# Stick-breaking attention: scores with queries on partitions, the sum over later keys as a reversed scan, and a projection split of two and six blocks

## The chip, the cores and the metric

The kernel runs on one core of one Trainium2 chip. The metric is the time on the device in microseconds for one execution, lower is better. All matrix work is in float32, and the inputs and outputs live in HBM.

## What is computed

One decoder layer, for a prompt of 1024 tokens and for 8 sample tokens with a paged past of 4096 keys each:

```
shift, scale, gate = split(silu(c) @ w_ada + b_ada, 3)
h = rmsnorm(x, g_pre) * (1 + scale) + shift
hc, bc, cc, gc, q, k, v, ga = split(h @ w_in)            # eight parts of 512 columns
ya = rmsnorm(bc * conv3(cc * hc), g_conv) * silu(gc)
yb = rmsnorm(attend(q, k, v), g_attn) * silu(ga)
y  = x + gate * rmsnorm(concat(ya, yb) @ w_out, g_post)

# attend, 8 heads of 64, strictly causal (key s < query t):
z = q.k / sqrt(64) + b_h
log_keep = log_sigmoid(-z) where s < t, else 0
after    = sum of log_keep over the later keys s' with s < s' < t
a = exp(log_sigmoid(z) + after) where s < t, else 0
o = a @ v
```

So each weight needs a sum of log(1+exp(z)) over all later keys of its query. Writing softplus(z) for that logarithm, the log weight is z minus the sum of softplus over the key itself and the later keys.

## The kernel before, in words

The program is written engine by engine, with semaphores between the engines; the order on each engine is the order of the code. There are four groups of two heads. Each group walks 32 slots (`SLOTS`), and the same slots carry three kinds of work:

- **Decode.** In each slot SyncE loads two pages of the K cache into `kring` (four buffers), GpSimd multiplies them with the query (`prod`, L483, two buffers), and VectorE reduces the product in the next slot (`reduce_pair`, L949). GpSimd's product of slot t waits until the reduction of product t-2 is done. V pages are multiplied by TensorE in eight quads for each sequence (`value_quad`).
- **Projection.** TensorE multiplies `hT` with the weights of the group in chunks of 344 columns, eight blocks of 128 rows to a chunk (`project`). A float32 matmul shows as two instructions in the trace. In slots 8 to 31 an attention unit u = t - 8 and half a chunk (four blocks) share a slot.
- **Prompt attention.** A unit of `UNITS` is (c, i, h): half c of the queries (512 columns), key block i (128 keys, on the partitions), head h. Both heads of a key block make a pair, an even and an odd unit. A unit is 128 to 512 columns wide; 24 units make a group.

One unit goes like this. TensorE computes both heads' scores in the even slot (`scores`) into one of three PSUM banks `Z`, and a matmul with a bf16 mask hides the unseen keys of a diagonal block. VectorE adds the bias and clamps (L867), ScalarE takes Exp and Ln (`sp`), VectorE takes the maximum with the raw score (L873). The result is split for the fp32r matmuls: ScalarE writes `sp_hi`, VectorE `sp_lo` (L885). VectorE keeps a running sum `later` over the key blocks already done (`add_later`, L970 and L972), ScalarE and GpSimd split that into `later_hi` and `later_lo` (L490). TensorE adds the suffix sums to the scores in PSUM (`suffix`): one triangular matmul each on `sp_hi` and `sp_lo`, one matmul with minus ones each on `later_hi` and `later_lo`. ScalarE's Exp of the bank gives the weights `av`, and TensorE multiplies them with the values (`outputs`), the head pair side by side on the output partitions. `scores(u)` comes after `outputs(u - 4)` and a V quad in the even slot, and `suffix(u - 1)` stands between two blocks and two blocks of the projection in each slot.

Of the kernel before, what the change touches and what calls it, by code (L numbers as in the profile page):

```python
# [71 lines left out]
RUPD = [u for u, (c, i, h) in enumerate(UNITS) if i > 0]  # L72
# [5 lines left out]


def first_col(u):  # L80

    c, i, h = UNITS[u]
    return max(0, P * (i - 4 * c))
# [10 lines left out]
def stick_breaking_mixer(nc, x_prompt, x_sample, c_prompt, c_sample, cache_k, cache_v, state_conv,  # L94
# [4 lines left out]
    with ctx:  # L99
# [26 lines left out]
        sp_hi = sb("sp_hi", [P, 2, QC], F32R)  # L126
        sp_lo = sb("sp_lo", [P, 2, QC], F32R)
        av = sb("av", [P, 4, QC])
        later = sb("later", [P, 2, QC])
        later_hi = sb("later_hi", [P, QC], F32R)  # L130
        later_lo = sb("later_lo", [P, QC], F32R)
# [44 lines left out]
        Z, OB, PJB, DB, MB = 0, 3, 4, 6, 7  # L176
# [24 lines left out]
        ln_done = sem("ln_done"); sp_ready = sem("sp_ready")  # L201
        hi_ready = sem("hi_ready"); lo_ready = sem("lo_ready")
        later_hi_ready = sem("later_hi_ready"); later_lo_ready = sem("later_lo_ready")
        c_full = sem("c_full"); later_ready = sem("later_ready")
# [80 lines left out]
        def _(sp_e):  # L285
# [114 lines left out]
            sp_e.wait_ge(lo_ready, NU * GROUPS)  # L400
# [53 lines left out]
        def _(pool):  # L454
# [20 lines left out]
            def body(g, first, last):  # L475
                for t in range(SLOTS):
# [33 lines left out]
        def _(act):  # L510
# [107 lines left out]

            def body(g, first, last):
                act.preload_act_table_set(ACT_SET)  # L620
                for t in range(SLOTS + 1):
                    u = t - 8
                    if 0 <= u < NU:
                        lo, z = first_col(u), sp[:, u % 2, first_col(u):QC]
                        act.wait_ge(zc_ready, NU * g + u + 1)
                        run(z, z, ACT.Exp, exp_done)
                        act.wait_ge(exp_done, NU * g + u + 1)
                        run(z, z, ACT.Ln, ln_done, bias=1.0)
                    if 1 <= u <= NU:
                        v, lo = u - 1, first_col(u - 1)  # L630
                        head = UNITS[v][2]
                        act.wait_ge(c_full, NU * g + v + 1)
                        if not (first and v < 4):
                            act.wait_ge(pv_done, NU * g + v - 3)
                        run(av[:, v % 4, lo:QC], ps[:, Z + v % 3, lo:QC], ACT.Exp, a_ready,
                            bias=bsb[:, bass.ds(2 * g + head, 1)])
                    if 0 <= u < NU:

                        act.wait_ge(sp_ready, NU * g + u + 1)
                        run(sp_hi[:, u % 2, first_col(u):QC], z, ACT.Copy, hi_ready)  # L640
                    if u - 2 in RUPD:
                        w, lo = u - 2, first_col(u - 2)
                        act.wait_ge(later_ready, len(RUPD) * g + RUPD.index(w) + 1)
                        run(later_hi[:, lo:QC], later[:, UNITS[w][2], lo:QC], ACT.Copy, later_hi_ready)
# [18 lines left out]

                decode_ln(g, 1)
                evac(g, first, last, 21)
# [41 lines left out]
        def _(v):  # L707
# [17 lines left out]
            v.wait_ge(dve_const, 8)  # L725
# [6 lines left out]
            v.wait_ge(dve_const, 12)  # L732
# [77 lines left out]
            def body(g, first, last):  # L810
# [43 lines left out]
                for t in range(SLOTS):  # L854
# [4 lines left out]
                    if u >= 0:  # L859
# [3 lines left out]
                        if not (first and u < 2):  # L863
                            v.wait_ge(lo_ready, NU * g + u - 1)
# [603 lines left out]
```

## Time and profile before

| | |
|---|---|
| time, median of 3 runs | 977.85 us (975.02 to 979.13) |
| the profiled execution | 981.96 us |
| its span in the trace | 980.2 us |
| TensorE busy | 887.8 us, 91% |
| VectorE busy | 594.9 us, 61% |
| ScalarE busy | 370.9 us, 38% |
| GpSimd busy | 407.6 us, 42% |
| DMA | 189.11 MB, mean 193 GB/s |

TensorE's matmuls are pipelined, and a record holds the time until its last result; so the time that a matmul takes from the next one is the difference of two starts and less than its duration. The busy share is the union of the records. The span holds a start, four groups that look alike, and an output stage.

### The profile page before, as it was taken

The numbers are of one execution on the slowest core, as the hardware profiler recorded it, in microseconds if no ns is written. First come the engines' busy times: TensorE is split into PE (matmuls) and PEld (weight loads), VectorE is DVE, ScalarE is ACT, GpSimd is POOL, SyncE is SP. The second block draws the span as 40 slices with busy tenths as digits, with TensorE's granted clock in tenths as the row PEclk, the third lists the DMA queues.
The fourth block names the chain that finished last, engine by engine and source line by source line (L and its number), as shares of the span: only waits on it lengthen the run. The fifth ranks groups of instructions, "written<-read, shape, count | busy, mean of one in ns | idle before, by whom it ended". The sixth has DMA issues, their size and how long they took to land.

```text
span 980.2 us, 15526 instructions
## 1 busy us (share of the span) xinstructions
PE 887.8 (91%) x3961; PEld 501.5 (51%) x3961; DVE 594.9 (61%) x853; ACT 370.9 (38%) x721; POOL 407.6 (42%) x234
## 2 busy tenths in 40 slices
PE   1899987899999879999999899999997999999996
PEld 0556744445675544455765444567554445534442
DVE  2443789885436697854357988633679875322334
ACT  6211354763202546632026475320264753121122
POOL 1007455673073646730746477207364772010000
PEclk9989999999999999999999999999999999989999
DMA  9967536466278764663777646647866566565101
GB/s 329 332 218 258 157 118 197 158 215 214 100 234 253 231 202 145 213 195 111 236 246 248 198 166 196 194 131 235 263 213 215 163 192 226 193 216 169 69 22 45
DMA packets 128052, 189.11 MB, mean 193 GB/s; under 512 B 9680, under 2 KB 50685, under 8 KB 127952
## 3 DMA queue, kind: packets, MB, share of 16 engines
q1 hardware_dynamic: 96752, 172.27, 53.8%
q10 hardware_dynamic: 31200, 15.73, 5.7%
q8 instruction: 36, 0.59, 0.2%
q14 instruction: 64, 0.52, 0.2%
HBM read 179.49 MB, written 8.49 MB: 192 GB/s over the span
## 4 chain that ended last, share of the span: by engine, by line
PE 37%; issue 26%; POOL 21%; SPq 8%; DMA 4%; DVE 2%; POOLq 1%; ACT 0%; DVEq 0%; ACTq 0%
PE ps L1095 37%; POOL prod L483 19%; SPq L346 3%; SPq L338 3%; POOL later_lo L490 3%; DMA ring<-in_w_ada_dram 2%; DMA ring<-in_cache_k_dram 1%; SPq L306 1%; DMA hT<-in_w_out_dram 1%; DVE zd L953 0%; POOLq L480 0%; DMA ring<-in_cache_v_dram 0%; DVE zb L819 0%; DVE sp_lo L885 0%; DVE qb L808 0%
## 5 line engine op out<-in xcount | busy, mean ns | idle before, releaser
L1095 PE MATMUL ps<-hT,wsl 128*128 128x344 f32 x1344 | 431.5, 463 | 2.3 <-issue 2.3
L483 POOL TENSOR_TENSOR prod<-ring,qb 128x1024 f32<-128x1024 f32 x128 | 311.0, 2437 | 233.6 <-DVE qb L808 156.8
L1095 PEld LDWEIGHTS ps<-hT,wsl 128*128 128x128 f32 x1344 | 249.1, 192 | 142.4 <-issue 32.7
L953 DVE TENSOR_REDUCE zd<-prod 128x16 f32<-128x1024 f32 x128 | 155.0, 1211 | 40.4 <-POOL prod L483 40.4
L512 ACT ACTIVATE sp<-sp 128x512 f32<-128x512 f32 (+3 forms) x192 | 100.5, 524 | 157.3 <-DVE sp L867 153.7
L490 POOL TENSOR_TENSOR later_lo<-later,later_hi 128x512 fp32r<-128x512 f32 (+3 forms) x80 | 87.0, 1087 | 163.0 <-ACT later_hi L512 162.9
L867 DVE TENSOR_SCALAR sp<-ps,bsb 128x512 f32<-128x512 f32 (+3 forms) x96 | 58.8, 612 | 88.7 <-PE ps L1095 88.1
L885 DVE TENSOR_TENSOR sp_lo<-sp,sp_hi 128x512 fp32r<-128x512 f32 (+3 forms) x96 | 65.2, 679 | 19.7 <-ACT sp_hi L512 18.5
L1095 PE MATMUL ps<-ring,apad 128*8 128x512 f32 x512 | 69.7, 613 | 6.9 <-DMA ring<-in_cache_v_dram 6.9
L1095 PE MATMUL ps<-hT,xy 128*128 128x512 f32 x160 | 73.3, 601 | 1.3 <-DMA hT<-in_w_out_dram 1.2
L873 DVE SCALAR_TENSOR_TENSOR sp<-ps,bsb,sp 128x512 f32<-128x512 f32 (+3 forms) x96 | 59.1, 616 | 18.8 <-ACT sp L512 17.8
L1095 PE MATMUL ps<-sp_hi,ntri 128*128 128x512 f32 (+3 forms) x96 | 54.1, 564 | 16.6 <-ACT sp_hi L512 16.6
L512 ACT ACTIVATE av<-ps,bsb 128x512 f32<-128x512 f32 (+3 forms) x96 | 54.7, 570 | 32.2 <-PE ps L1095 31.5
L1095 PEld LDWEIGHTS ps<-wsl,hT 128*128 128x128 f32 (+1 forms) x576 | 63.4, 181 | 6.4 <-issue 5.0
L1095 PE MATMUL ps<-wsl,hT 128*128 128x128 f32 (+1 forms) x576 | 65.9, 276 | 0.0
L512 ACT ACTIVATE sp_hi<-sp 128x512 fp32r<-128x512 f32 (+3 forms) x96 | 50.2, 523 | 29.7 <-DVE sp L873 28.7
L1095 PEld LDWEIGHTS ps<-hT,xy 128*128 128x128 f32 x160 | 30.4, 193 | 42.6 <-issue 38.9
L1095 PE MATMUL ps<-later_lo,nones 128*128 128x512 f32 (+3 forms) x80 | 30.5, 381 | 19.6 <-POOL later_lo L490 19.5
L1095 PE MATMUL ps<-qT,kT 64*128 64x512 f32 (+3 forms) x192 | 44.0, 535 | 4.0 <-ACT av L512 4.0
L505 POOL TENSOR_TENSOR rs<-ss,half 128x1 f32<-128x1 f32 x8 | 4.3, 542 | 91.8 <-DVE ss L1079 91.8
L1095 PE MATMUL ps<-av,vN 128*64 128x512 f32 (+3 forms) x192 | 41.9, 515 | 0.0
L512 ACT ACTIVATE later_hi<-later 128x512 fp32r<-128x512 f32 (+3 forms) x80 | 38.9, 486 | 0.0
(218 smaller groups left out, 831.9 us busy)
## 6 DMA issues: line engine op xcount, KB each, us to landing
ring<-in_cache_k_dram SPq DMA_DIRECT2D x256, 256.0 KB, 2.9
ring<-in_cache_v_dram SPq DMA_DIRECT2D x256, 256.0 KB, 2.9
wsl<-in_w_in_dram ACTq DMA_DIRECT2D x30, 512.0 KB, 5.2
ring<-in_w_ada_dram SPq DMA_DIRECT2D x6, 2048.0 KB, 12.0
xy<-in_x_prompt_dram SPq DMA_DIRECT2D x2, 2048.0 KB, 10.6
out_dram<-oT SPq DMA_DIRECT2D x8, 512.0 KB, 3.7
ring<-in_x_prompt_dram SPq DMA_DIRECT2D x8, 512.0 KB, 7.7
hT<-in_w_out_dram SPq DMA_DIRECT2D x5, 512.0 KB, 6.8
```

What stands on the lines that cost most here:

```text
L306: sp_e.dma_start(xs, x_sample.rearrange("b l d -> (b l) d")).then_inc(small_in, 16)
L338: _, numbers = nc.values_load_multi_w_load_instructions(pages[0:1, bass.ds(seq * PAGES + (PAGES - 2 - r), 2)], engines=[mybir.EngineType.S ...
L346: sp_e.dma_start(dst[:, j, :], src).then_inc(full, 16)
L483: pool.tensor_tensor(prod[:, t % 2].rearrange("p (j c) -> p j c", j=2), kring[:, t % 4], qb[:, t // 16].unsqueeze(1).to_broadcast([P, 2, H ...
L490: pool.tensor_tensor(later_lo[:, first_col(u):QC], later[:, UNITS[u][2], first_col(u):QC], later_hi[:, first_col(u):QC], ALU.subtract).the ...
L505: pool.tensor_tensor(rs[:, 20 + t % 2:21 + t % 2], ss[:, 20 + t % 2:21 + t % 2], half[:, 0:1], ALU.pow).then_inc(m_rstd, 1)
L512: nc.scalar.activation(out, in_, func, **kw).then_inc(done, 1)
L867: v.tensor_scalar(sp[:, u % 2, lo:QC], ps[:, Z + u % 3, lo:QC], bsb[:, bass.ds(2 * g + h, 1)], CLAMP, ALU.add, ALU.min).then_inc(zc_ready, 1)
L873: v.scalar_tensor_tensor(sp[:, u % 2, lo:QC], ps[:, Z + u % 3, lo:QC], bsb[:, bass.ds(2 * g + h, 1)], sp[:, u % 2, lo:QC], ALU.add, ALU.ma ...
L885: v.tensor_tensor(sp_lo[:, u % 2, lo:QC], sp[:, u % 2, lo:QC], sp_hi[:, u % 2, lo:QC], ALU.subtract).then_inc(lo_ready, 1)
L953: v.tensor_reduce(zd[:, t // 16, :, r:r + 2], prod[:, t % 2].rearrange("p (j h d) -> p h j d", j=2, h=NH), AX_X, ALU.add)\
L1095: return nc.tensor.matmul(out, l, r, start=start, stop=stop, skip_group_check=True)
```

## The change

The operands of the score matmul change places, so that 128 queries lie on the partitions and up to 512 keys on the free axis. A unit is now (t, b0, nb, h): query block t, key blocks b0 to b0 + nb - 1, head h. Query blocks 0 to 3 are one part, 4 to 7 are two, later keys first. There are again 24 units of 128 to 512 columns for each group, with the same sum of widths, in another order.

The sum over later keys now lies along the free axis. VectorE computes the clamped score `zc`; ScalarE writes what the clamp took off (`rise`, Relu of the raw score with the bias lowered by 40), then Exp and Ln into `sp`. VectorE's `tensor_tensor_scan` runs backwards over the keys with `rise` and `sp` as its two inputs (`sums`), and a subtraction gives the log weights in `zc` (`log_weights`). For a query block in two parts, the sum of the first is carried to the second (`carry`). TensorE transposes the log weights by blocks of 128 into the PSUM bank `TB` (`turn`), and ScalarE's Exp writes `av` with keys on the partitions again (`weights`). The splits into high and low parts, the running sum `later`, and the four suffix matmuls are gone. The output matmuls work in blocks of 128 queries by 128 keys. The projection gives two blocks to an even slot and six to an odd one (`EVEN_KS = 2`), and all of a slot's blocks now stand behind `turn`.

```
-UNITS = [(c, i, h) for c in range(2) for i in range(4 * c + 3, -1, -1) for h in range(2)]
+PARTS = [(t, 0, t + 1) for t in range(4)]
+for t in range(4, TT):
+    PARTS += [(t, t - 3, 4), (t, 0, t - 3)]
+UNITS = [(t, b0, nb, h) for t, b0, nb in PARTS for h in range(2)]
+EVEN_KS = 2
...
-                    if t - 10 in RUPD:
-                        u = t - 10
-                        pool.wait_ge(later_hi_ready, len(RUPD) * g + RUPD.index(u) + 1)
-                        pool.tensor_tensor(later_lo[:, first_col(u):QC], later[:, UNITS[u][2], first_col(u):QC],
-                                           later_hi[:, first_col(u):QC], ALU.subtract).then_inc(later_lo_ready, 1)
...
+            def weights(g, u, first):
+                act.wait_ge(lwT_full, NU * g + u + 1)
+                if not (first and u < 4):
+                    act.wait_ge(pv_done, NU * g + u - 3)
+                run(av[:, u % 4, 0:P * UNITS[u][2]], ps[:, TB, 0:P * UNITS[u][2]], ACT.Exp, a_ready)
...
                     if 0 <= u < NU:
-                        lo, z = first_col(u), sp[:, u % 2, first_col(u):QC]
+                        lo, head = first_col(u), UNITS[u][3]
+                        if u >= 2 and u % 2 == 1:
+                            weights(g, u - 2, first)
                         act.wait_ge(zc_ready, NU * g + u + 1)
-                        run(z, z, ACT.Exp, exp_done)
+                        if not (first and u < 2):
+                            act.wait_ge(lw_ready, NU * g + u - 1)
+                        run(rise[:, u % 2, lo:QC], ps[:, Z + u % 2, 0:QC - lo], ACT.Relu, rise_ready,
+                            bias=bsh[:, bass.ds(2 * g + head, 1)])
+                        z = sp[:, u % 2, lo:QC]
+                        run(z, zc[:, u % 3, lo:QC], ACT.Exp, exp_done)
                         act.wait_ge(exp_done, NU * g + u + 1)
                         run(z, z, ACT.Ln, ln_done, bias=1.0)
-                        run(sp_hi[:, u % 2, first_col(u):QC], z, ACT.Copy, hi_ready)
-                        run(later_hi[:, lo:QC], later[:, UNITS[w][2], lo:QC], ACT.Copy, later_hi_ready)
+                    if u >= 2 and u % 2 == 0:
+                        weights(g, u - 2, first)
...
+                    if u >= 1 and u % 2 == 0:
+                        log_weights(g, u - 1, first)
                     if u >= 0:
...
+                        v.tensor_scalar(zc[:, u % 3, lo:QC], ps[:, Z + u % 2, 0:QC - lo],
+                                        bsb[:, bass.ds(2 * g + h, 1)], CLAMP, ALU.add, ALU.min).then_inc(zc_ready, 1)
+                    if u >= 1 and u % 2 == 1:
+                        log_weights(g, u - 1, first)
                     if t > 0:
                         reduce_pair(g, t - 1)
...
+            def log_weights(g, u, first):
+                v.wait_ge(rise_ready, NU * g + u + 1)
+                v.wait_ge(ln_done, NU * g + u + 1)
+                if u in CARRIED:
+                    start = carry[:, h:h + 1]
+                v.tensor_tensor_scan(back(sums[:, par_, lo:QC]), back(rise[:, par_, lo + 1:QC + 1]),
+                                     back(sp[:, par_, lo:QC]), start, ALU.add, ALU.add).then_inc(scan_done, 1)
+                v.wait_ge(scan_done, NU * g + u + 1)
+                if u in CARRIES:
+                    v.tensor_tensor(carry[:, h:h + 1], sums[:, par_, 0:1], rise[:, par_, 0:1], ALU.add)\
+                        .then_inc(carry_ready, 1)
+                v.tensor_tensor(zc[:, u % 3, lo:QC], zc[:, u % 3, lo:QC], sums[:, par_, lo:QC], ALU.subtract)\
+                    .then_inc(lw_ready, 1)
...
+                def turn(u):
+                    lo, nb = first_col(u), UNITS[u][2]
+                    pe.wait_ge(lw_ready, NU * g + u + 1)
+                    if not (first and u == 0):
+                        pe.wait_ge(a_ready, NU * g + u)
+                    for j in range(nb):
+                        last = nc.tensor.transpose(ps[:, TB, P * j:P * (j + 1)],
+                                                   zc[:, u % 3, lo + P * j:lo + P * (j + 1)], ident[:, :])
+                    last.then_inc(lwT_full, 1)
...
+                    if u < NU and u % 2 == 0:
+                        scores(u)
+                    if u >= 2:
+                        turn(u - 2)
                     if u < NU:
...
-                        ks = range(0, 4) if u % 2 == 0 else range(4, 8)
+                        ks = range(0, EVEN_KS) if u % 2 == 0 else range(EVEN_KS, KT)
```

The order of instructions shows where the pieces stand. On TensorE before, one even and one odd slot of 512-wide units with a V quad ahead of each even slot (`qT,kT` are the scores, `hT,wsl` is the projection, `av,vN` are the outputs; a count is of float32 matmuls, not of trace instructions):

```order
L1095 MATMUL ps<-qT,kT 128x512 [waits a_ready]
L1095 MATMUL ps<-qT,kT 128x512
L1095 MATMUL ps<-hT,wsl 128x344 [waits pj_free]
L1095 MATMUL ps<-hT,wsl 128x344
L1095 MATMUL ps<-sp_hi,ntri 128x512 [waits hi_ready]
L1095 MATMUL ps<-later_hi,nones 128x384 [waits later_hi_ready]
L1095 MATMUL ps<-later_lo,nones 128x384 [waits later_lo_ready]
L1095 MATMUL ps<-sp_lo,ntri 128x512 [waits lo_ready]
L1095 MATMUL ps<-hT,wsl 128x344 x4
L1095 MATMUL ps<-sp_hi,ntri 128x512 [waits hi_ready]
L1095 MATMUL ps<-later_hi,nones 128x512 [waits later_hi_ready]
L1095 MATMUL ps<-later_lo,nones 128x512 [waits later_lo_ready]
```

The changed kernel, on TensorE, from the scores of the unit pair 20 and 21 (three key blocks in `turn`, since it turns the pair ahead, which is three blocks wide):

```order
L1092 MATMUL ps<-kT,qT 128x512 [waits rise_ready,zc_ready]
L1092 MATMUL ps<-kT,qT 128x512
L1092 MATMUL ps<-ident_b,unseen 128x128 x2
L1253 MATMUL ps<-ident,zc 128x128 [waits a_ready,lw_ready]
L1253 MATMUL ps<-ident,zc 128x128 x2
L1092 MATMUL ps<-hT,wsl 128x344 [waits pj_free]
L1092 MATMUL ps<-hT,wsl 128x344
L1253 MATMUL ps<-ident,zc 128x128 [waits a_ready,lw_ready]
L1253 MATMUL ps<-ident,zc 128x128 x2
L1092 MATMUL ps<-hT,wsl 128x344 x6
L1092 MATMUL ps<-av,vN 64x128 [waits a_ready]
L1092 MATMUL ps<-av,vN 64x128 x5
```

Two blocks of the projection now lie between the two `turn`s of a pair, and the second `turn` also waits for `a_ready`, ScalarE's Exp that empties the one bank `TB`.

On VectorE before, an even slot of a 512-wide unit, and the clamp of the next:

```order
L867 TENSOR_SCALAR sp<-ps,bsb 128x512 [waits later_ready,lo_ready,z_full]
L953 TENSOR_REDUCE zd<-prod 128x8x2 [waits prod_ready]
L873 SCALAR_TENSOR_TENSOR sp<-ps,bsb,sp 128x512 [waits ln_done]
L970 COPY later<-sp 128x128 [waits later_lo_ready]
L972 TENSOR_TENSOR later<-later,sp 128x384
L885 TENSOR_TENSOR sp_lo<-sp,sp_hi 128x512 [waits hi_ready,c_full]
L867 TENSOR_SCALAR sp<-ps,bsb 128x512 [waits later_ready,lo_ready,z_full]
```

In the changed kernel, an odd slot (the scan is listed here as SCALAR_TENSOR_TENSOR; ISA rows are waits):

```order
L870 TENSOR_SCALAR zc<-ps,bsb 128x512
L956 ISA
L957 ISA [waits rise_ready]
L959 ISA [waits ln_done]
L964 SCALAR_TENSOR_TENSOR sums<-rise,sp 128x512 [waits lw_ready]
L966 ISA
L968 TENSOR_TENSOR carry<-sums,rise 128x1 [waits scan_done]
L970 TENSOR_TENSOR zc<-zc,sums 128x512
L945 ISA
L947 TENSOR_REDUCE zd<-prod 128x8x2 [waits prod_ready]
```

The reduction of the decode product, which stood right behind the clamp, now stands behind the scan and the subtraction. In an even slot `log_weights` stands even ahead of the clamp.

## Rows read from the trace of the kernel before

**Rows 1.** The page's first part: busy us, share of the span, instructions.

```profile
PE 887.8 (91%) x3961; PEld 501.5 (51%) x3961; DVE 594.9 (61%) x853; ACT 370.9 (38%) x721; POOL 407.6 (42%) x234
```

**Rows 2.** Timeline of TensorE, third group: start us, duration us, what, count, [idle before].

```profile
498.85 0.49 PE L1095 MATMUL ps<-qT,kT 64*128 64x128 f32 x4
...
600.88 1.13 PE L1095 MATMUL ps<-qT,kT 64*128 64x512 f32 x4
...
602.94 0.66 PE L1095 MATMUL ps<-sp_hi,ntri 128*128 128x512 f32 x1
603.43 0.40 PE L1095 MATMUL ps<-later_hi,nones 128*128 128x512 f32 x1
...
604.14 2.48 PE L1095 MATMUL ps<-hT,wsl 128*128 128x344 f32 x8
...
607.93 0.50 PE L1095 MATMUL ps<-later_lo,nones 128*128 128x512 f32 x1 [0.86 <-POOL later_lo L490]
...
609.76 1.08 PE L1095 MATMUL ps<-av,vN 128*64 128x512 f32 x4
610.77 1.06 PE L1095 MATMUL ps<-ring,apad 128*8 128x512 f32 x8
611.76 1.13 PE L1095 MATMUL ps<-qT,kT 64*128 64x512 f32 x4
...
620.69 1.08 PE L1095 MATMUL ps<-av,vN 128*64 128x512 f32 x4
```

**Rows 3.** Waits of TensorE: us in total, times, longest us.

```profile
PE ps L1095 <- POOL later_lo L490: 19.5, 30, 0.9
PE ps L1095 <- ACT sp_hi L512: 16.6, 11, 3.6
...
PE ps L1095 <- ACT av L512: 4.0, 5, 2.1
PE ps L1095 <- DVE sp_lo L885: 3.6, 7, 0.8
```

**Rows 4.** Timeline of the other engines in the same pair of slots.

```profile
602.35 0.75 DVE L867 TENSOR_SCALAR sp<-ps,bsb 128x512 f32<-128x512 f32 x1 [1.86 <-PE ps L1095]
...
603.14 1.30 ACT L512 ACTIVATE sp<-sp 128x512 f32<-128x512 f32 x2 [2.84 <-DVE sp L867]
...
607.83 2.37 POOL L483 TENSOR_TENSOR prod<-ring,qb 128x1024 f32<-128x1024 f32 x1
...
609.55 1.20 DVE L972 TENSOR_TENSOR later<-later,sp 128x512 f32<-128x512 f32 x1
```

**Rows 5.** Timeline of GpSimd and VectorE in the fourth group.

```profile
738.81 2.35 POOL L483 TENSOR_TENSOR prod<-ring,qb 128x1024 f32<-128x1024 f32 x1 [2.21 <-DVE zd L953]
...
738.91 2.34 DVE L970 COPY later<-sp 128x128 f32<-128x128 f32 x1
```

**Rows 6.** Groups of instructions by form on VectorE: busy us, mean ns of one | idle.

```profile
L953 DVE TENSOR_REDUCE zd<-prod 128x16 f32<-128x1024 f32 x128 | 155.0, 1211 | 40.4 <-POOL prod L483 40.4
...
L885 DVE TENSOR_TENSOR sp_lo<-sp,sp_hi 128x512 fp32r<-128x512 f32 x48 | 33.0, 688 | 10.2 <-ACT sp_hi L512 9.0
...
L832 DVE TENSOR_TENSOR_SCAN zx<-keep,tsh 128x256 f32<-128x256 f32 x8 | 5.5, 692 | 0.3
...
L978 DVE SCALAR_TENSOR_TENSOR tmp<-gcb,tmp 128x1032 f32<-128x1032 f32 x4 | 4.9, 1221 | 0.0
...
L825 DVE TENSOR_TENSOR spd<-zb,zx 128x256 f32<-128x256 f32 x8 | 3.3, 418 | 20.9 <-ACT zx L512 20.9
```

**Rows 7.** The same view of ScalarE and TensorE.

```profile
L512 ACT ACTIVATE av<-ps,bsb 128x512 f32<-128x512 f32 x48 | 32.7, 680 | 31.1 <-PE ps L1095 30.6
...
L1095 PE MATMUL ps<-av,vN 128*64 128x512 f32 x96 | 25.9, 618 | 0.0
...
L1282 PE MATMUL ps<-ident,kT 128*128 128x128 f32 x32 | 4.8, 273 | 0.0
...
L1095 PE MATMUL ps<-av,vN 128*64 128x128 f32 x32 | 3.7, 313 | 0.0
```

More of the change, by code:

```diff
@@ L125, in stick_breaking_mixer @@
         sp = sb("sp", [P, 2, QC])
-        sp_hi = sb("sp_hi", [P, 2, QC], F32R)
-        sp_lo = sb("sp_lo", [P, 2, QC], F32R)
+        zc = sb("zc", [P, 3, QC])
+        rise = sb("rise", [P, 2, QC + 1])
+        sums = sb("sums", [P, 2, QC])
+        carry = sb("carry", [P, 2])
+        bsh = sb("bsh", [P, NH])
+        last2 = sb("last2", [P, 2])
+        naught = sb("naught", [P, 2])
         av = sb("av", [P, 4, QC])
-        later = sb("later", [P, 2, QC])
-        later_hi = sb("later_hi", [P, QC], F32R)
-        later_lo = sb("later_lo", [P, QC], F32R)
         qsP = sb("qsP", [P, HALF])
@@ L662, in body @@
                         decode_a(g, 0, first)
+                evac(g, first, last, 21)
+                weights(g, NU - 1, first)
                 decode_ln(g, 1)
-                evac(g, first, last, 21)
                 evac(g, first, last, 22)
@@ L724, in _ @@
             v.memset(tsh[:, :, :], 0.0).then_inc(dve_const, 1)
-            v.wait_ge(dve_const, 8)
+            v.memset(rise[:, :, QC:QC + 1], 0.0).then_inc(dve_const, 1)
+            v.memset(naught[:, :], 0.0).then_inc(dve_const, 1)
+            v.wait_ge(dve_const, 10)
             v.memset(keep[:, :, 0:1], 0.0).then_inc(dve_const, 1)
@@ L777, in _ @@
                                     ALU.mult, ALU.add).then_inc(h_ready, 1)
+            link(v.tensor_scalar(bsh[:, :], bsb[:, :], -CLAMP, None, ALU.add))
             PRO = links[0]
@@ L912, in body @@
                         decode_log_weights(0)
+                log_weights(g, NU - 1, first)
                 reduce_pair(g, SLOTS - 1)
@@ L955, in reduce_pair @@
                     .then_inc(red_done, 1)
-            def add_later(g, u, first):
-                c, i, h = UNITS[u]
-                lo, di = first_col(u), i - 4 * c
-                if u not in RUPD:
-                    return
-                before = RUPD.index(u) - 1
-                if before > 0:
-                    v.wait_ge(later_lo_ready, len(RUPD) * g + before)
-                elif not first:
-                    v.wait_ge(later_lo_ready, len(RUPD) * g)
-                fresh = P if di >= 0 else 0
-                if fresh:
-                    ins = v.tensor_copy(later[:, h, lo:lo + P], sp[:, u % 2, lo:lo + P])
-                if lo + fresh < QC:
-                    ins = v.tensor_tensor(later[:, h, lo + fresh:QC], later[:, h, lo + fresh:QC],
-                                          sp[:, u % 2, lo + fresh:QC], ALU.add)
-                ins.then_inc(later_ready, 1)
+            def log_weights(g, u, first):
+                h = UNITS[u][3]
+                lo, par_ = first_col(u), u % 2
+                back = lambda ap: ap[:, ::-1]
+                v.wait_ge(rise_ready, NU * g + u + 1)
+                v.wait_ge(ln_done, NU * g + u + 1)
+                if not (first and u < 2):
+                    v.wait_ge(lw_ready, NU * g + u - 1)
+                start = 0.0
+                if u in CARRIED:
+                    v.wait_ge(carry_ready, len(CARRIED) * g + CARRIED.index(u) + 1)
+                    start = carry[:, h:h + 1]
[7 more added lines that the diff above has]
+                    .then_inc(lw_ready, 1)
             def silu_min(g, x, k):
@@ L1273, in outputs @@
                         pe.wait_ge(o_free, g + 1)
-                    for h in range(2):
-                        mm(ps[HD * h:HD * (h + 1), OB, lo:QC], vN[:, i, HD * h:HD * (h + 1)],
-                           av[:, (u + h) % 4, lo:QC], i == 4 * c + 3, i == 0).then_inc(pv_done, 1)
+                    cols = slice(P * (t % 4), P * (t % 4 + 1))
+                    for j in range(nb):
+                        for h in range(2):
+                            o = mm(ps[HD * h:HD * (h + 1), OB, cols], vN[:, b0 + j, HD * h:HD * (h + 1)],
+                                   av[:, (u + h) % 4, P * j:P * (j + 1)],
+                                   j == 0 and (t < 4 or b0 > 0), j == nb - 1 and b0 == 0)
+                            if j == nb - 1:
+                                o.then_inc(pv_done, 1)
                 def key_rows(n):
```

105 lines of the change are left out of this document (28 added, 77 removed).

## The prediction

> **What bounds the kernel now.** I read the page first: TensorE is busy for 887.8 of 980.2 us [rows 1], so TensorE sets the time, and a change counts by what it does to the spacing of TensorE's instructions. Then TensorE's waits: of its idle time in the groups, 19.5 us are for GpSimd's `later_lo`, 16.6 for `sp_hi`, 4.0 for `av`, 3.6 for `sp_lo` [rows 3], 43.7 us or 10.9 for each of the four groups. Then the timeline of one pair of 512-wide units [rows 2]. From one pair of scores to the next are 611.76 - 600.88 = 10.88 us. In it 16 projection instructions go at 0.31 each (8 in 2.48), so a block of two instructions costs 0.62; both heads' scores and outputs and a V quad cost about 1.0 each (609.76 to 610.77 to 611.76); and from `later_hi` to the projection, three suffix matmuls, 0.71, so 0.24 for 512 columns. The stage in which attention runs, 24 slots of a group, lasts 620.69 - 498.85 = 121.8 us [rows 2]. All I change lies there, four times.
>
> **Removed on TensorE.** The suffix matmuls of a group have 18,432 columns on `sp_hi` and `sp_lo` (24 units, 9,216 columns, twice) and 14,336 on the two `later` parts (7,168 twice). At 0.24 us for 512 columns that is 15 us a group. Their waits go with them, 10.9 us, and with what each costs beyond its record (an estimate: some 13 waits a group, 53 in all by [rows 3], each with about 0.15 to refill the pipeline), so 13. Removed: 28 us a group.
>
> **Added on TensorE.** 72 transposes a group. The 32 of `kT` were busy for 4.8 us, 0.15 each with the fill [rows 7]; in rows of four behind other matmuls I take 0.13, so 9.4 us. The outputs: 72 matmuls of 128 columns take the place of 24 of up to 512, so 144 instructions for 48. The 128-column form shows 3.7/32 = 0.115 each, in batches of four with a start each; the 512-column form 25.9/96 = 0.27, a quarter of which is 0.067 [rows 7]. Those are the two bounds, 9.7 and 16.6 us; in batches of up to 16 I take 0.09, 13 us, against 10.5 now. So the new work is 9.4 + 2.5 = 12 us. If that were all, a group would win 16 us, the kernel 64.
>
> **The new wait on TensorE.** `turn(u - 1)` in the odd slot needs the bank that `weights(u - 2)` empties, and ScalarE does that at the end of the even slot, behind Relu, Exp and Ln of u, which wait for the clamp of u, which waits for the scores of u. For a wide pair, from the start of the scores: the clamp starts after 1.47 (600.88 to 602.35) and ends so that ScalarE starts at 2.26 (603.14) [rows 2, 4]; Relu from PSUM has no row, so I take 0.68 as for `av` [rows 7] (0.63 if it were like Exp from SBUF); Exp and Ln 1.30 [rows 4]; the Exp of the turned bank 0.68, and some 0.2 for the steps between. The bank is free after 5.15 us. TensorE has for that time scores 1.06, a turn 0.5 and two blocks 1.24, 2.8 us. So it stands still for 2.3 us in each wide pair. That is what the split of two and six decides: with four blocks ahead of the turn, the wait would be 1.1. For narrower pairs clamp and activations shrink by 0.1 to 0.16 a block each; I get 2.2 to 2.5 for the six pairs whose even unit has 4 blocks, 1.8 for three, 1.3 for two, and 0.9 or nothing for one: 20 us a group. The chain alone therefore gives -28 + 12 + 20 = +4 us a group, +16 in all.
>
> **VectorE and GpSimd.** This is the term that I think decides. The rows show that the two cannot read SBUF for two-input work at once: VectorE's add started at 609.55 took 1.20 and ended at 610.75, 0.55 after GpSimd's product (607.83 + 2.37 = 610.20); without GpSimd such an add takes 0.68 [rows 4, 6]. The copy of 128 columns at 738.91 took 2.34 and ended 0.09 after the product that began at 738.81 [rows 5]. The reductions, 1.21 at all 128 places [rows 6], do not wait. The Trainium skill states this in "SBUF — State Buffer", section "SBUF: two separate sides": the shared port pair is an exclusive lock for a whole instruction, also for a VectorE instruction with two SBUF inputs against a GpSimd one that reads SBUF. By that rule, the trace agrees for adds and copies; the scan, which has two SBUF inputs, has in this trace no product beside it, so no row decides it for the scan.
>
> Now `log_weights` is a scan and a subtraction of that kind for each unit, and the reduction stands behind them. The reduction of slot t releases the next product. So a loop closes: reduction, product 2.37 (with the lock), scan, subtraction, in half of the slots the clamp, reduction. The scan: 692 ns for 256 columns, where two-input work takes 418 for 256 and 688 for 512 [rows 6], so 0.27 for 256 columns above a start of 0.15; the scan then has 0.54 for 256, and 1.23 us for 512 (1.38 if simply doubled). The page "DVE: opcode table, instruction layouts, handler registers and perf-mode slots" of the Trainium skill, section "Datapath and trigger behaviour", says the scan runs at half throughput; the row agrees.
>
> A group's loop over 24 slots: products with their wake-up 24 x 2.44 = 58.6; reductions 24 x 1.13 = 27.1 by start to start; scans 12 x 1.23 + 4 x (0.96 + 0.69 + 0.42) = 23.0; subtractions 12 x 0.69 + 4 x (0.55 + 0.42 + 0.28) = 13.3; the step from scan to subtraction 24 x 0.15 = 3.6; the clamps of even slots 7.3; the carries 2. That is 135, less about 8 for starts that overlap, 127 us. VectorE's other work in the stage (four steps of the two SiLUs at 1.22 [rows 6] or more, the decode weights, copies out of PSUM) is about 16 us, of which some hides under the products: 127 to 139 us for a stage that now takes 121.8. The bounds of the term are thus the chain alone, +4 us a group, and the full loop, +17. Wide pairs without other work come out near the chain (5.15 + 0.5 + 3.7 + 1.4 + 1.0 = 11.8 us against 10.9), the pairs with SiLU and decode steps near the loop or above (13). I take the middle, +10.5.
>
> **At no cost.** GpSimd loses its 80 subtractions (off the path once nobody waits); ScalarE does four passes instead of five; the scan of two columns and the copy at the group's end lie under TensorE's last chunks; the few memsets and the bias copy lie under the first projections. If K pages came late, GpSimd would wait, but each slot gets longer.
>
> **The sum.** 981.96 + 4 x 10.5 = 1024 for the profiled kind of execution; that one lies 4 us above the median of the runs, so 1020 us.
>
> **Rivals.** (1) The scan isn't caught by the lock, or the products slip between: then the chain alone, 981.96 + 16 - 4 = 994 us, 975 to 1003. For it: the scan has no row beside a product. Against it: adds of the same kind are caught, and the subtraction is one. Chance 0.20. (2) Faster: the transposed bank is free in time because VectorE and ScalarE reach unit u earlier than in the rows, and TensorE saves the removed work and waits. It decides when the chain of 5.15 us falls under 2.8 plus what TensorE has left; whole, 982 - 64 - 4 = 914, half of it 946; I give 914 to 972 a chance of 0.12. Against it: each of the chain's steps has a row, and the order on ScalarE is fixed. (3) The loop binds in every slot and the outputs cost the upper bound: above 982 + 4 x (17 + 3.6) - 4, so from 1045 on. Chance 0.06. My forecast, chain and loop together, 1003 to 1045, has 0.62.
>
> **Numbers.** About 0.5%, 5 us, is what a measurement of this kernel can tell from no change. Faster by more comes from (2) and a sliver of (1): 0.13. Within 0.5% is the low end of (1): 0.07. Slower: 0.80. The range takes the forecast's own and most of (1): 980 to 1045.
>
> **What would show it.** In the changed profile: TensorE busy less than before, and a wait for ScalarE's `av` ahead of the transposes of some 100 us in all, 2 us or more at each odd slot; no other large wait of TensorE. Scans of 512 columns at 1.23 us when alone and up to 3.6 beside a product; products back to back with scans and never beside them. Pairs of slots of 11 to 13.5 us. I would be wrong if scans run beside products without stretching, if the wait ahead of the transposes is under 1 us a pair, or if the 128-column outputs cost far from 0.09 an instruction.

## The result, and the profile after

| | before | changed |
|---|---|---|
| time, median | 976.91 us (975.02 to 979.13, 4 runs) | 1017.71 us (1015.25 to 1019.49, 4 runs) |
| profiled execution, its span | 981.96 us, 980.2 us | 1019.49 us, 1017.7 us |

The ratio is 1.0415, 95% interval 1.0378 to 1.0452: the change makes the kernel 4% slower. The forecast was 1020 us. The sum of its terms comes out within 3 us; its parts do not, as the experiments show. Medians and ranges hold all executions of a kernel, while the ratios leave out the few (in e5 and e11) that came out over 1.5% above its fastest.

The page of the changed kernel, first the busy times, then the granted clock in 40 slices:

```profile
PE 867.2 (85%) x4281; PEld 504.6 (50%) x4281; DVE 684.1 (67%) x772; ACT 329.0 (32%) x641; POOL 340.7 (33%) x154
...
PEclk9989989899999889999999989999998999999999
```

Against [rows 1] TensorE is busy for 20.6 us less, in a span that is 37.5 us longer: it has 58 us more of idle time. The waits of TensorE say where (us in total, times, longest us):

```profile
PE ps L1253 <- ACT av L512: 99.9, 43, 5.2
PE ps L1092 <- DMA ring<-in_cache_v_dram: 7.2, 7, 1.6
```

The 43.7 us of four waits in [rows 3] are gone, and one wait of 99.9 us has come, the one ahead of the transposes. It is the 58 us almost by itself (99.9 - 43.7 = 56.2). The timeline of TensorE shows it in a wide pair, the partner of [rows 2] (start us, duration us, [idle before]):

```profile
602.96 1.13 PE L1092 MATMUL ps<-kT,qT 64*128 64x512 f32 x4
...
604.15 0.39 PE L1253 MATMUL ps<-ident,zc 128*128 128x128 f32 x2
604.38 1.32 PE L1092 MATMUL ps<-hT,wsl 128*128 128x344 f32 x4
608.04 0.69 PE L1253 MATMUL ps<-ident,zc 128*128 128x128 f32 x2 [2.34 <-ACT av L512]
608.52 5.07 PE L1092 MATMUL ps<-hT,wsl 128*128 128x344 f32 x12
...
615.10 0.92 PE L1092 MATMUL ps<-kT,qT 64*128 64x384 f32 x4
...
620.27 0.66 PE L1253 MATMUL ps<-ident,zc 128*128 128x128 f32 x4 [2.52 <-ACT av L512]
620.76 5.33 PE L1092 MATMUL ps<-hT,wsl 128*128 128x344 f32 x12
...
632.85 0.55 PE L1253 MATMUL ps<-ident,zc 128*128 128x128 f32 x3 [1.98 <-ACT av L512]
633.23 3.64 PE L1092 MATMUL ps<-hT,wsl 128*128 128x344 f32 x12
```

The pair that begins at 602.96 takes 12.14 us where that of [rows 2] took 10.88. It holds two things. One is the wait of 2.34 us that was forecast. The other was not: twelve projection instructions take 5.07 and 5.33 us in two pairs and 3.64 in the third. The windows of the same stretch, and one inside it, tell why (us; busy of each engine with its instructions; granted clock; DMA share; GB/s):

```profile
582.00:603.00 21.00, 17.29 (x90) 9.28 (x86) 20.20 (x22) 11.34 (x22) 10.24 (x4) 0.92 0.63 194
603.00:628.00 25.00, 20.14 (x98) 10.84 (x94) 23.60 (x21) 10.02 (x19) 11.95 (x5) 0.86 0.73 210
628.00:656.00 28.00, 24.39 (x140) 13.17 (x136) 22.17 (x22) 11.05 (x20) 7.91 (x3) 1.00 0.53 162
...
608.10:611.30 3.20, 3.20 (x7) 2.09 (x8) 3.17 (x4) 2.87 (x5) 1.10 (x1) 0.50 0.78 248
```

In the two slow pairs the granted clock is 0.86 on average. From 608.10 on, right behind the wait of 2.34 us, it is 0.50, that is 1.2 GHz; from 628 on it is 1.00, all at 2.4 GHz. One projection instruction follows the next after 0.573 us at 1.2 GHz and after 0.289 us at 2.4. The groups by form (busy us, mean ns | idle before) give what the steps of the prediction need:

```profile
L1092 PE MATMUL ps<-hT,wsl 128*128 128x344 f32 x1344 | 441.1, 480 | 2.1 <-issue 2.1
L1253 PE MATMUL ps<-ident,zc 128*128 128x128 f32 x288 | 54.0, 299 | 99.9 <-ACT av L512 99.9
L1092 PE MATMUL ps<-av,vN 128*64 128x128 f32 x576 | 42.1, 281 | 0.0
...
L964 DVE TENSOR_TENSOR_SCAN sums<-rise,sp 128x512 f32<-128x512 f32 x40 | 79.1, 1978 | 5.3 <-ACT sp L512 4.4 <-issue 0.8
...
L970 DVE TENSOR_TENSOR zc<-zc,sums 128x512 f32<-128x512 f32 x48 | 40.8, 850 | 0.5
...
L829 DVE TENSOR_TENSOR spd<-zb,zx 128x256 f32<-128x256 f32 x8 | 11.1, 1387 | 22.1 <-ACT zx L512 22.1
```

A scan of 512 columns takes 1978 ns on average: of the 48 (with the 8 that start from `carry`) 24 take 1.2 to 1.3 us, the other 24 more, up to 3.39. That is no cost of its own: the timeline of all engines around the longest wait shows one that takes 1.21, and one of a quarter of its columns that takes 1.94.

```profile
566.29 3.27 POOL L489 TENSOR_TENSOR prod<-ring,qb 128x1024 f32<-128x1024 f32 x1 [4.53 <-DVE zd L947]
...
567.34 2.50 DVE L829 TENSOR_TENSOR spd<-zb,zx 128x256 f32<-128x256 f32 x1
...
569.76 1.21 DVE L964 TENSOR_TENSOR_SCAN sums<-rise,sp 128x512 f32<-128x512 f32 x1
...
571.09 0.68 DVE L970 TENSOR_TENSOR zc<-zc,sums 128x512 f32<-128x512 f32 x1
571.69 0.34 DVE L870 TENSOR_SCALAR zc<-ps,bsb 128x128 f32<-128x128 f32 x1
...
573.06 0.58 ACT L512 ACTIVATE av<-ps 128x512 f32<-128x512 f32 x1
...
573.24 2.36 POOL L489 TENSOR_TENSOR prod<-ring,qb 128x1024 f32<-128x1024 f32 x1 [3.68 <-DVE zd L947]
...
573.70 1.00 PE L1253 MATMUL ps<-ident,zc 128*128 128x128 f32 x4 [4.77 <-ACT av L512]
573.93 1.94 DVE L964 TENSOR_TENSOR_SCAN sums<-rise,carry,sp 128x128 f32<-128x128 f32 x1
```

Read it as a chain. The product of 566.29 ends at 569.56. The decode step `spd`, which takes 0.42 alone [rows 6], was begun at 567.34 and ends only at 569.84. Behind it stand the scan, the subtraction and then the clamp of the next unit (571.69); ScalarE can only then work on that unit, and only after it on `av` (573.06); and TensorE gets the bank at 573.70, 4.77 us late. The short scan of 573.93 ends at 575.87, and the product beside it at 575.60.

### The profile page after: what moved, and what is told of

It is laid out like the page before. It is cut to its first block, busy times and chain, and to the rows that moved or that the text cites. A ratio compares the mean times of both kernels' runs of the same rounds, so it can differ in the third digit from the quotient of the medians.

```text
span 1017.7 us, 15737 instructions
## 1 busy us (share of the span) xinstructions
PE 867.2 (85%) x4281; PEld 504.6 (50%) x4281; DVE 684.1 (67%) x772; ACT 329.0 (32%) x641; POOL 340.7 (33%) x154
## 3 DMA queue, kind: packets, MB, share of 16 engines
q1 hardware_dynamic: 96752, 172.27, 52.9%
## 4 chain that ended last, share of the span: by engine, by line
PE 42%; DVE 10%; issue 9%; SPq 8%; ACT 4%; DMA 2%; POOL 1%; DVEq 1%; ACTq 0%; POOLq 0%
PE ps L1092 40%; DVE sums L964 5%; SPq L352 4%; SPq L344 4%; PE ps L1253 2%; DVE zc L870 2%; ACT sp L512 2%; ACT av L512 1%; DMA ring<-in_cache_v_dram 1%; ACT rise L512 1%; POOL prod L489 1%; DVE zd L947 1%; DMA hT<-in_w_out_dram 1%; DVE zc L970 0%; DVE gab L979 0%
## 5 line engine op out<-in xcount | busy, mean ns | idle before, releaser
L489 POOL TENSOR_TENSOR prod<-ring,qb 128x1024 f32<-128x1024 f32 x128 | 328.1, 2570 | 496.0 <-DVE zd L947 290.1
L1253 PE MATMUL ps<-ident,zc 128*128 128x128 f32 x288 | 54.0, 299 | 99.9 <-ACT av L512 99.9
L964 DVE TENSOR_TENSOR_SCAN sums<-rise,sp 128x512 f32<-128x512 f32 (+3 forms) x64 | 135.2, 2112 | 5.8 <-ACT sp L512 4.9
L512 ACT ACTIVATE rise<-ps,bsh 128x512 f32<-128x512 f32 (+3 forms) x96 | 55.7, 581 | 173.9 <-DVE zc L870 173.5
L870 DVE TENSOR_SCALAR zc<-ps,bsb 128x512 f32<-128x512 f32 (+3 forms) x96 | 58.6, 610 | 59.9 <-PE ps L1092 59.3
L970 DVE TENSOR_TENSOR zc<-zc,sums 128x512 f32<-128x512 f32 (+3 forms) x96 | 69.1, 720 | 2.2
L964 DVE TENSOR_TENSOR_SCAN sums<-rise,carry,sp 128x128 f32<-128x128 f32 (+3 forms) x32 | 60.5, 1889 | 2.8 <-ACT sp L512 2.3
L512 ACT ACTIVATE av<-ps 128x512 f32<-128x512 f32 (+3 forms) x96 | 46.2, 481 | 28.3 <-PE ps L1253 28.0
L512 ACT ACTIVATE sp<-sp 128x512 f32<-128x512 f32 (+3 forms) x96 | 50.2, 523 | 3.0
L512 ACT ACTIVATE sp<-zc 128x512 f32<-128x512 f32 (+3 forms) x96 | 49.7, 518 | 0.0
L1092 PE MATMUL ps<-kT,qT 64*128 64x512 f32 (+3 forms) x192 | 44.0, 535 | 0.0
```

The costliest lines, as they stand in the source:

```text
L489: pool.tensor_tensor(prod[:, t % 2].rearrange("p (j c) -> p j c", j=2), kring[:, t % 4], qb[:, t // 16].unsqueeze(1).to_broadcast([P, 2, H ...
L512: nc.scalar.activation(out, in_, func, **kw).then_inc(done, 1)
L870: v.tensor_scalar(zc[:, u % 3, lo:QC], ps[:, Z + u % 2, 0:QC - lo], bsb[:, bass.ds(2 * g + h, 1)], CLAMP, ALU.add, ALU.min).then_inc(zc_re ...
L964: v.tensor_tensor_scan(back(sums[:, par_, lo:QC]), back(rise[:, par_, lo + 1:QC + 1]), back(sp[:, par_, lo:QC]), start, ALU.add, ALU.add). ...
L970: v.tensor_tensor(zc[:, u % 3, lo:QC], zc[:, u % 3, lo:QC], sums[:, par_, lo:QC], ALU.subtract)\
L1092: return nc.tensor.matmul(out, l, r, start=start, stop=stop, skip_group_check=True)
```

## The experiments

Two theories stood. **Lock**: an instruction of VectorE with two SBUF inputs, the scan too, and a GpSimd product exclude each other, so a loop of product, scan, subtraction and reduction paces the stage, and TensorE's wait shows it. **Chain**: the fixed order scores, clamp, Relu, Exp, Ln, weights is what costs, and the products have little to do with it. Times are medians, and each ratio is to the kernel before on the same chip. The runs were spread over chips on which the kernel before read 976.91 to 982.71 us, so a difference between times of two runs is good to about 6 us: the 67 us of e1 are 71 by the ratios, the 12 us of e3 are 17.

**e1_small_product.** GpSimd multiplies only the first 64 of 512 columns of each page, so the decode scores are incomplete; everything else is as changed.

```diff
-    prod[...], kring[:, t % 4], qb[:, t // 16]...
+    prod[...][:, :, 0:64], kring[:, t % 4][:, :, 0:64], qb[:, t // 16, 0:64]...
```

> GpSimd multiplies only the first 64 of 512 columns of each page, so the decode scores are left incomplete; the reductions and everything else keep their size. GpSimd's product falls from 2.4 us to about 0.6. If the lock between GpSimd and VectorE costs what I think, the 512-wide scans go back to 1.2 us and the time falls to what the chain for the transposed bank leaves, 985 to 1000 us, with 1.5 to 2 us of wait at each odd transpose still there. If the products are beside the point and the chain alone made the kernel slower, it stays at 1010 to 1018.

Measured: 950.22 us (949.68 to 951.01), ratio 0.969 (0.9641 to 0.9738). Its waits of TensorE, and two groups by form:

```profile
PE ps L1253 <- ACT av L512: 63.9, 43, 3.1
```

```profile
L964 DVE TENSOR_TENSOR_SCAN sums<-rise,sp 128x512 f32<-128x512 f32 x40 | 51.0, 1274 | 7.5 <-ACT sp L512 6.0 <-issue 1.4
...
L1092 PE MATMUL ps<-hT,wsl 128*128 128x344 f32 x1344 | 417.6, 460 | 0.6 <-issue 0.6
```

The scan falls to 1274 ns, and the kernel not to the 994 us that the prediction gave for the chain alone (985 to 1000 before this run) but 44 us lower, below the kernel before. The products, their length and their lock together, cost the changed kernel 67 us, and without them the chain is 31 us faster than the kernel before (981.11 us on that chip, with full products). Both terms had been sized wrongly, in opposite directions.

**e2_weights_first.** ScalarE empties the bank `TB` (`weights(u - 2)`) ahead of Relu, Exp and Ln in every slot, not in odd ones alone.

```diff
-    if u >= 2 and u % 2 == 1:
+    if u >= 2:
         weights(g, u - 2, first)
...
-    if u >= 2 and u % 2 == 0:
+    if u == NU:
         weights(g, u - 2, first)
```

> ScalarE's Exp of the transposed bank stands ahead of Relu, Exp and Ln in the even slots too, as it already does in the odd ones, so the bank is free about 2.5 us after the start of the scores and TensorE need not wait for it. By the chain theory alone the 100 us of waits ahead of the transposes go and the time falls to 920 to 945. By mine, the loop of VectorE and GpSimd remains and the wait only changes its name (the log weights of VectorE instead of av of ScalarE): 995 to 1012.

Measured: 1000.29 us (997.68 to 1007.95), ratio 1.0227 (1.0162 to 1.0293). The wait is not gone but has another name:

```profile
PE ps L1253 <- DVE zc L970: 72.2, 33, 4.9
```

TensorE now waits for VectorE's subtraction, since scans still take 1965 ns. So the order on ScalarE was worth 17 us, and behind it stands the loop, as my range had it.

**e3_four_four.** The projection split four and four (`EVEN_KS = 4`), so that two more blocks lie ahead of the second transpose.

> The projection is split four and four again, nothing else. Two more blocks, 1.24 us, lie ahead of the odd transpose, so its wait shrinks by up to 1.2 us a pair. If the chain alone binds, 48 pairs win up to 1.2 us each against a wait that is moved elsewhere only in part: 965 to 990. If the loop of VectorE and GpSimd holds, most comes back as a wait elsewhere: 1005 to 1015.

Measured: 1005.46 us (1001.35 to 1008.34), ratio 1.024 (1.0184 to 1.0295). The wait falls from 99.9 to 87.7 us in 40 places. Two blocks of 0.62 ahead of each of 43 transposes would be some 50 us; 12 came off the wait and 12 off the time, at the low edge of the range for the loop. The rest moved with it.

**e4_psum_sums.** The direct test of the lock, with the full product: Ln writes into the PSUM bank of the scores, the scan works there in place, and the subtraction reads it there. Neither has two SBUF inputs now. The bank is held longer, so the next scores wait for the subtraction.

```diff
-    run(z, z, ACT.Ln, ln_done, bias=1.0)
+    run(ps[:, Z + u % 2, 0:QC - lo], z, ACT.Ln, ln_done, bias=1.0)
...
-    v.tensor_tensor_scan(back(sums[...]), back(rise[...]), back(sp[...]), ...)
+    v.tensor_tensor_scan(back(bank), back(rise[...]), back(bank), ...)
...
-    v.tensor_tensor(zc[...], zc[...], sums[...], ALU.subtract)
+    v.tensor_tensor(zc[...], zc[...], bank, ALU.subtract)
...
-    pe.wait_ge(rise_ready, NU * g + u)
+    pe.wait_ge(lw_ready, NU * g + u)
```

> Ln writes into the PSUM bank of the scores, the scan works in place there, and the subtraction reads the sums from there; so scan and subtraction have one SBUF input each. The scores of the pair after next wait for the subtraction instead of Relu. If two SBUF inputs are what GpSimd's product locks out, the 512-wide scans stay near 1.3 us whatever GpSimd does, and the time falls to about the same as with the small product, 985 to 1002. If the scan is locked for another reason, or the cost was not the lock, nothing changes or it gets worse: 1015 to 1030.

Measured: 988.84 us (986.09 to 991.62), ratio 1.0084 (1.0058 to 1.011). Its scan by form, and its waits:

```profile
L965 DVE TENSOR_TENSOR_SCAN ps<-rise,ps 128x512 f32<-128x512 f32 x40 | 49.0, 1225 | 7.0 <-ACT ps L512 5.6 <-issue 1.3
```

```profile
PE ps L1254 <- ACT av L512: 50.7, 39, 2.0
PE ps L1093 <- DVE zc L971: 35.2, 16, 5.7
```

The time is in the expected range. With one operand in PSUM the scan takes 1225 ns beside the same 2.4 us products, and none of the 48 of 512 columns more than 1.29 us, though 36 of them overlap a product: it is the two SBUF inputs that make it wait. This settles why the scan is stretched. 29 us came back although the fix brought a wait of 35 us of its own, and VectorE's decode steps with two SBUF inputs stay caught (`spd` 1465 ns). How much of the 67 us is the lock and how much the mere length of the products is not parted further.

**e6_first_small.** e2 and e1 together (the decode scores incomplete again): order and product both taken away.

> Weights first together with GpSimd's product of 64 columns (decode scores left incomplete). Both suspected costs are out, and only TensorE's own work is left: 950 less most of its 64 us of waits for av, 890 to 910. If it stays above 930, something else binds that neither theory names.

Measured: 898.01 us (894.86 to 902.18), ratio 0.9146 (0.909 to 0.9201), as expected. The largest wait of TensorE in the groups, for `zc`, is 10.7 us in all. So with nothing in their way the changed operands are 85 us faster than the kernel before on the same chip, where the prediction gave 64 "if that were all". (A part of the 85 may be the small product's own; the kernel before was not run with it.)

**e7_add_for_scan.** The scan is replaced by an addition of the same operands, so that the sum over later keys is left out. It takes the lock as well, for 0.69 instead of 1.23 us.

> The scan is replaced by an addition of the same two inputs with the same reversed patterns, so the sum over later keys is left out. It takes 0.69 us for 512 columns instead of 1.23 when alone, and still has two SBUF inputs. By the loop of VectorE and GpSimd the 96 instructions save up to 0.54 us each at 512 columns, 39 us in all, and most of it shows: 980 to 990. If the wait for GpSimd's product hides the scan's own length, it stays at 1005 to 1018.

Measured: 993.75 us (991.23 to 998.4), ratio 1.0128 (1.0068 to 1.0188), between the two ranges. The addition of 512 columns takes 1427 ns on average, so it is caught too; some half of the scan's own work gives back 24 us.

**e8_clamp_first.** VectorE clamps the new unit ahead of `log_weights` in even slots too, so that ScalarE can start before the scan.

> VectorE's clamp stands ahead of the log weights in the even slots too, as in the odd ones. The chain for the transposed bank then starts without waiting for a scan and subtraction that stand behind a product, but the log weights of the odd unit are ready one clamp later. By my theory the two meet at this place, so it wins part of the extra: 990 to 1008. If the loop's length alone counts, the order inside it changes nothing: 1012 to 1020.

Measured: 1000.06 us (998.16 to 1001.41), ratio 1.0185 (1.0129 to 1.0241). The same 17 us as in e2, and TensorE's wait is now 44.6 us for the subtraction and 42.7 for `av`. Either order alone breaks the chain at one place; that the loop then binds is how I read the waits.

**e5_first_psum.** e2 and e4 together, meant to beat both kernels.

> Both edits together: weights first on ScalarE in the even slots, and Ln, scan and sums in the PSUM bank. If the lock and the order on ScalarE are the two costs and stand apart, the 51 us of waits for av that the PSUM kernel has go to a large part, while its 35 us of waits of the scores for the subtraction stay: 989 less 30 to 50, 940 to 958, faster than the kernel before at 977 to 981. If VectorE is then the limit by its own work, it stays at 975 to 990.

Measured: 980.01 us (973.8 to 988.72, 12 runs), ratio 0.9968 (0.9937 to 0.9998). This missed: the same time as before, 22 us above the expected range. It lies in the range given for a VectorE that is the limit by its own work, but VectorE is busy for only 57% of the span. The waits:

```profile
PE ps L1093 <- DVE zc L971: 69.2, 26, 7.6
PE ps L1093 <- DMA ring<-in_cache_v_dram: 16.0, 10, 2.8
```

The transposes wait no more, but the scores do, for the bank that the fix itself holds until the subtraction. And the mean granted clock is 0.953, the lowest of the profiled executions; TensorE is busy for 855.6 us, 21 more than in e6 for the same instructions.

**e9_first_psum_in.** As e5, but the sums go back to SBUF and the scores wait only for the scan. The cut shows the two lines against the changed kernel.

```diff
-    back(sp[:, par_, lo:QC]), start, ...
+    back(ps[:, Z + par_, 0:QC - lo]), start, ...
...
-    pe.wait_ge(rise_ready, NU * g + u)
+    pe.wait_ge(scan_done, NU * g + u)
```

> ScalarE turns the weights first in every slot, and Ln writes into the PSUM bank of the scores as in the run e5_first_psum, but the scan's sums go to SBUF again and the next scores wait for the scan alone, not for the subtraction. In e5_first_psum (980.0 us) TensorE waited 69.2 us, 26 times, at the scores for the subtraction, which stands 0.68 us behind the scan. Mine (what is left over in e5 is this wait, which the fix itself made): each of the 26 waits is shorter by 0.68 to 0.85 us, 18 to 22 us in all, less some 4 us because the subtraction has two SBUF inputs again and is stretched (0.85 in place of 0.68 in 24 of 48): 962 to 970 us. Rival (the clock: TensorE's granted clock of 0.953 in e5 is what holds it, and waits only move): 976 to 984 us, with the wait for the scores shorter and another one grown by as much.

Measured: 961.04 us (955.79 to 969.06), ratio 0.9817 (0.9766 to 0.9867): faster than both kernels, with nothing left out, and 1 us below the expected 962 to 970. Its waits and the two steps by form:

```profile
PE ps L1092 <- DVE sums L964: 59.0, 30, 6.8
PE ps L1092 <- DMA ring<-in_cache_v_dram: 17.7, 10, 2.6
```

```profile
L964 DVE TENSOR_TENSOR_SCAN sums<-rise,ps 128x512 f32<-128x512 f32 x40 | 48.6, 1214 | 5.3 <-ACT ps L512 4.2 <-issue 1.1
L970 DVE TENSOR_TENSOR zc<-zc,sums 128x512 f32<-128x512 f32 x48 | 37.5, 780 | 0.5
```

The scan is free, the subtraction is caught now and then (780 for 681 ns with the sums in PSUM), and the wait of the scores is 10 us shorter in all. Between the profiled executions the span fell by 17.7 us (979.6 to 961.9); 9 of them are TensorE busy for less (846.3 for 855.6), at a clock of 0.964.

**e10_first_psum_in_k4 and e11_first_psum_k4.** e9 and e5 with the split of four and four.

> The run e9_first_psum_in with the projection blocks parted four and four in place of two and six. In the changed kernel this took 12 us out (1005.5 for 1017.7), since the even slot, which held two blocks and waited longest, got work. Mine (the waits stand at the even slots, ahead of the scores, and two more blocks ahead of them cover part): 8 to 14 us under e9, 950 to 962 us, a version that beats both kernels. Rival (the waits just move to the odd slots, the loop of scores, scan and subtraction sets the pace): within 4 us of e9.

> The run e5_first_psum with the projection blocks parted four and four in place of two and six. Mine (the 69.2 us of waits at the scores stand at even slots, as the 87 us did in the changed kernel): 966 to 974 us for 980.0. Rival (the waits move to the odd slots): 977 to 983 us.

Measured: 966.21 us (960.94 to 972.98), ratio 0.9861 (0.9817 to 0.9905), and 980.45 us (969.78 to 988.07, 12 runs), ratio 0.9994 (0.9964 to 1.0024). My expectation failed in both; the rival held in e11, and in e10 but for 1 us. The even split wins nothing once the wait stands ahead of the scores (60.9 us for `sums` in e10, 59.0 in e9). My explanation, that the two blocks then only change sides of it, was not tried by itself.

## Why the prediction was right, point by point

**The total, and the new wait.** 1020 forecast, 1017.7 measured. By the distance of a group's first scores from those of the group two further on, a group took (516.34 - 107.32) / 2 = 204.5 us; before, (498.85 - 106.38) / 2 = 196.2; so +8.3 where +10.5 was said. The place was right: a wait ahead of the second transpose, "some 100 us in all", was 99.9, and no other large wait of TensorE came. Its spread was wider than said: 2 us or more in 20 of the 43 places and not at each, and pairs of slots of 7.5 to 15.0 us instead of 11 to 13.5.

**Removed and added on TensorE: mis-sized.** e1 is "the chain alone", and its group takes (482.67 - 104.87) / 2 = 188.9 us, 7.3 less than before, where the step said 4 more. The error of 11.3 us a group has two parts that the rows show. The wait is 63.9 us in all, 16 a group, not 20. And the work was taken at -5 a group (28 removed less the 11 of recorded waits, 12 added), while TensorE's busy time fell by (887.8 - 841.0) / 4 = 11.7. The busy times of single forms must not be compared for this, because the record of a matmul runs on under the next one of another form. I count each matmul from its start to the start of the next, or to its own end if that comes first; these times add up to the busy time:

| us | before | e1 |
|---|---|---|
| projection and suffix matmuls | 488.9 | 408.4 |
| outputs | 39.2 | 38.8 |
| transposes of the log weights | none | 35.1 |

So the suffix matmuls were worth (488.9 - 408.4) / 4 = 20.1 us a group, where the step had 15, and 17 with the refill. The price came from the three that go in 0.71; the whole piece in [rows 2], from `sp_hi` at 602.94 to the projection at 604.14, takes 1.20 for four, 0.30 each instead of 0.24, and the narrow ones cost more for their columns. The outputs cost nothing more than before, where the step added 2.5: the 576 instructions take 0.067 us each, the lower bound and not the 0.09 taken. The transposes cost 8.8 us a group, 0.12 each (0.11 for the two at 604.15 of the changed kernel), where 0.13 was taken. Together -20.1 - 0.1 + 8.8 = -11.4, which is the -11.7.

**The products of GpSimd: right in kind, more than twice too small in size.** "Scans of 512 columns at 1.23 us when alone" holds (1.21 at 569.76; 1225 ns in e4). "Up to 3.6 beside a product" is borne out by half of the scans of 512 columns: up to 3.39, 1978 ns on average. "Never beside them" can't be read off the records, in which a caught instruction is shown from its issue. But between e1 and the changed kernel lie 1017.71 - 950.22 = 67 us, by the same distances 204.5 - 188.9 = 15.6 a group, where the step added 6.5 to the chain. In the profiles the span grows by 68.8 us: 36.0 more of waiting for `av` (99.9 for 63.9), and 26.2 more of TensorE busy (867.2 for 841.0) on the same instructions. The second is the clock, which no step had: 0.958 for 0.982. By the trace's clock record TensorE works in the groups for 66.6 us at 1.2 GHz in the changed kernel and for 13.7 in e1. At 2.4 GHz the difference of 52.9 would take half, so it costs 26.4 us, all of the 26.2.

The term was built as the middle between the chain, +4, and the loop, a stage of 127 to 139 us. The stage of the third group, first scores to last outputs, measures 648.14 - 516.34 = 131.8 us against the 121.8 of [rows 2] and 599.67 - 482.67 = 117.0 in e1, and VectorE, caught instructions included, is busy for 93% of its first 121.7 us:

```profile
516.34:638.00 121.66, 97.60 (x488) 55.55 (x491) 113.27 (x113) 53.56 (x109) 56.70 (x22) 0.93 0.65 197
```

```profile
648.14 1.09 PE L1092 MATMUL ps<-av,vN 128*64 128x128 f32 x16
```

So the loop's own length was forecast well; what was wrong is the chain that it was averaged with. The rule that the prediction cited from the Trainium skill ("SBUF — State Buffer", section "SBUF: two separate sides") says that the lock holds for a VectorE instruction with two SBUF inputs against a GpSimd one that reads SBUF; by that rule, the runs agree, for the scan too, since e4 takes one of the inputs away and the stretch with it.

**The rivals.** (1) said that the scan isn't caught: wrong by e4, and its 994 us are not what the chain costs either. (2), faster because bank and weights are free in time, is refuted for the change as it stands, and was nearer to the worth of the operands than I gave it credit: e6 shows 898, below its 914. (3) did not come: the waits are hardly above the forecast, and the outputs are at the lower bound. Its sum was also worked out wrongly: 982 + 4 x (17 + 3.6) - 4 is 1060, not the 1045 from which its chance was counted.

So, as the sum was built, the number was right by two errors that nearly cancel, 11.3 us a group too much for the chain and 9.1 too little for the products and the clock; that they cancel to 3 us is luck. The mechanism, a loop of VectorE and GpSimd with the scan under the lock, which shows as a wait of TensorE, is what the runs confirm.

**What stays open.** When exactly the granted clock falls. The two runs with small products have 0.982 and 0.981; those with full ones and the new order 0.953 to 0.969; the kernel before, with full products, 0.98. So it is not the products by themselves. It goes with waits: in the groups of the changed kernel every stretch at 1.2 GHz begins during a wait of TensorE of 1.98 to 5.24 us or within 1.5 us of its end. But a wait of that length is not enough: e1 has 14 of about 1.98 us or more, and only four are followed by such a stretch (one is the projection of twelve that took 5.33 us behind a wait of 1.98). What decides between them, no run takes apart.

## What to carry to other kernels

When a step moves to VectorE, look at where its operands lie and what GpSimd does at that time: with two inputs in SBUF it queues behind each GpSimd product, and everything behind it in VectorE's order queues too; one input in PSUM frees it (e4), as long as the bank isn't needed sooner (e5 against e9). Price such a change by a run without the other engine's work as well as by rows, since here a chain and a product term that were each some 10 us a group off gave the right sum. Where two limits stand against each other, as the chain and the loop here, find out which one binds before taking their middle. And price matmuls by the distance of their starts: by the busy time of its form the projection seems to be 13.9 us cheaper in e1 than before (417.6 for 431.5), only because its records ran on under more other matmuls before.

## What the runs showed of the hardware

- The reversed scan with two SBUF inputs waits for GpSimd's product like an addition: 1978 ns on average for 512 columns beside products, 1274 beside small ones, 1225 with `sp` and the sums in PSUM (e4), 1214 with `sp` alone there (e9). Its length follows its columns only when it is alone: 128 columns took 1.94 us at 573.93.
- It works in both directions: the product, 2.36 us alone, took 3.27 at 566.29, where it was issued beside the SiLU step of VectorE with two SBUF inputs (1.22 at 566.13); its mean fell from 2570 ns to 2475 in e4.
- A wait of TensorE can cost more than its own length, by the lower clock that follows: twelve projection instructions that took 3.64 us at 2.4 GHz took 5.07 and 5.33 behind waits of 2.34 and 2.52 us, and in the changed kernel the stretches at 1.2 GHz cost 26 us more than in e1. They begin behind waits as short as 1.98 us, though not behind each.
